# The third expert's gate weights are loaded into the dense ring during routing, with the row selection halved, waits filled with matmuls and the constants split

### Which function is being tuned?

```python
for l in range(2):
    h = modulate(rmsnorm(x, g_norm1[l]), mod[0], mod[1])
    p = h @ w_in[l]
    y = merge_branches((attention(p), gmlp(p), mlstm(p)), gates(p), w_branch[l], w_out[l])
    x = x + mod[2] * y
    h = modulate(rmsnorm(x, g_norm2[l]), mod[3], mod[4])
    eid, wt = hier_route(h, ...)            # group of 8, then the top 2 experts in it
    x = x + mod[5] * moe_experts(h, eid, wt, w_gate[l], w_up[l], w_down[l])
# expert e on its rows X (blocks):  (silu(X @ w_gate[e]) * (X @ w_up[e])) @ w_down[e]
# w_gate, w_up: 1024 x 512, w_down: 512 x 1024, float32: 2 MB each, 6 MB an expert
out = rmsnorm(x[latent], g_final)
```

### What was edited?

1. In both layers the gate weights of the third expert (e = 2) are loaded into the whole dense ring once the output projection is done; its gate product reads them there. The first two input loads of layer 1, which stood there, are issued after the gathers of combine.
2. In layer 0, the selection of the next rows is cut into tiles (0, 1) before the turn and (2, 3) after it, and moe_x stands in the middle of the down product. ScalarE copies the rows after the turned activation.
3. keep_clock issues matmuls whose results nothing reads: 4 before positions() in both layers, 1 at the start of moe, 2 at the start of moe1, 5 and 3 in combine. VectorE in combine does add_last(3) ahead of weigh(3).
4. At the start only the first 272 columns of the constants are loaded first; the rest (about 0.7 MB) and the small parameters come behind the first two input loads.

```diff
+            first = CONST["sel"][1]
+            sp.dma_start(consts[:, 0:first], consts_in[:, 0:first]).then_inc(s_const, 16)
...
                     for g in range(2):
                         load(base_in[0] + g, win[g])
+                    sp.dma_start(consts[:, first:], consts_in[:, first:]).then_inc(s_const, 16)
+                    sp.dma_start(small[:, n:], small_in[0][:, n:]).then_inc(s_small[0].sem, 16)
...
+                sp.wait_ge(*since(wo_mm[l], KC))
+                sp.dma_start(ring[:, :], w_gate[l * E + 2]).then_inc(third_full[l].sem, 16)
                 if l == 0:
...
-                    for g in range(2):
-                        load(base_in[1] + g, win[len(WIN) + g])
...
+                both(1, True)      # expert 2: up and down only
+                with sp.Fori(2, E // 2) as j:
+                    both(j)
...
                     sp.wait_ge(cb_g[NTILE - 1], 32)
+                    for g in range(2):
+                        load(base_in[1] + g, win[len(WIN) + g])
...
+            def keep_clock(n, b):
+                for i in range(n):
+                    mm(bank[b], ones, consts[:, 0:512])
...
                 def expert(j, s, last=False, first=False, third=False):
...
-                    moe_gate_up(s, w, mo_gu[l])
+                    moe_gate_up(s, w, mo_gu[l], cut(ring, 0, KC, FE) if third else None)
                     if not last:
                         wait_alone(pe, *since(mo_oh[l], e + 2))
-                        moe_rows(l, 1 - s, mo_xs[l])
+                        moe_rows(l, 1 - s, mo_xs[l], tiles=(0, 1))
...
                     moe_turn(s, mo_aT[l])
                     if not last:
+                        moe_rows(l, 1 - s, mo_xs[l], tiles=(2, 3))
+                    pe.wait_ge(dn_full[s], 16 * j + 16)
+                    wait_alone(pe, *since(mo_ac[l], e + 1))
+                    moe_down(s, w, mo_d[l], (0, 1))
+                    if not last:
                         wait_alone(pe, *since(mo_xk[l], e + 2))
                         moe_x(mo_xT[l])
-                    pe.wait_ge(dn_full[s], 16 * j + 16)
-                    wait_alone(pe, *since(mo_ac[l], e + 1))
-                    moe_down(s, w, mo_d[l])
+                    moe_down(s, w, mo_d[l], (2, 3))
...
                 pe.wait_ge(*since(cb_r[l], late_no["r1"]))
+                keep_clock(5, 4)
                 turn(3)
                 for i in range(NTILE):
                     sums(i)
+                keep_clock(3, 4)
...
                     h2_turn(l, i)
+                keep_clock(4, 2)
                 positions(l)
...
                 add_last(2, 5)
+                add_last(3, 6)
                 weigh(3)
-                add_last(3, 6)
...
-            pool.wait_ge(s_const, 16)
+            pool.wait_ge(s_const, 32)
```

More of the change, by code:

```diff
@@ L75 @@
 CONST, CONST_W = offsets([
-    ("ident", P), ("ones", P), ("tri_f", P), ("tri_b", P), ("tri_x", P), ("mask_f", P), ("mask_b", P), ("rot", P),
-    ("cos", LAT), ("sin", LAT), ("sel", 16), ("iota", BLK), ("thr", STEPS), ("slots", NBLK[1]), ("eps", 1)])
+    ("ident", P), ("ones", P), ("sel", 16), ("tri_f", P), ("tri_b", P), ("tri_x", P), ("mask_f", P), ("mask_b", P), ("rot", P),
+    ("cos", LAT), ("sin", LAT), ("iota", BLK), ("thr", STEPS), ("slots", NBLK[1]), ("eps", 1)])
 def constants():
@@ L462, in build @@
         n2_u = counted("n2_scaled", KC)
-        sh_st = counted("shift_rows_stored", 32)
-        sh_ld = counted("shift_rows_spread", 16)
+        sh_mv = counted("shift_rows_stored_and_spread", 48)
+        third_full = counted("third_gate_full", 16)
         ro_br = counted("ro_bias_sums", 1)
@@ L593, in _ @@
             sp.dma_start(small[:, 0:n], small_in[0][:, 0:n]).then_inc(s_head, 16)
-            sp.dma_start(consts[:, :], consts_in).then_inc(s_const, 16)
+            first = CONST["sel"][1]
+            sp.dma_start(consts[:, 0:first], consts_in[:, 0:first]).then_inc(s_const, 16)
             sp.dma_start(xT.rearrange("p c t -> p (c t)"), xt_in).then_inc(s_x, 16)
@@ L598, in _ @@
                 sp.dma_start(o.rearrange("p (g n) -> p g n", g=2), wmod[2 * i:2 * i + 2].rearrange("g p n -> p g n")).then_inc(first_full[i], 16)
-            sp.dma_start(small[:, n:], small_in[0][:, n:]).then_inc(s_small[0].sem, 16)
             for l in range(L):
@@ L629, in _, with both @@
                         sp.sem_inc(mo_st[l][s].sem, 16)
-                    for g in range(2):
-                        load(base_in[1] + g, win[len(WIN) + g])
                     sp.wait_ge(*since(ro_in[l], 1))
                     sp.dma_start(small[:, :], small_in[1]).then_inc(s_small[1].sem, 16)
-                with sp.Fori(1, E // 2) as j:
+                def both(j, third=False):
                     for s in range(2):
                         wait_alone(sp, *since(mo_gu[l], 2 * j + (s - 1)))
-                        expert(l, s, 2 * j + s, gu_full[s], dn_full[s], (0, 1))
+                        expert(l, s, 2 * j + s, gu_full[s], dn_full[s], (1,) if third and s == 0 else (0, 1))
                         wait_alone(sp, *since(mo_d[l], 2 * j + (s - 1)))
@@ L992, in block_bases, with moe_rows @@
                 mm(bank[2][:, E:2 * E], o, const("tri_f", E)[:, 0:E]).then_inc(ro_ob[l].sem, 1)
-            def moe_rows(l, s, done_, ready=None):
+            def moe_rows(l, s, done_, ready=None, tiles=range(NTILE)):
                 n = len(TILES[l])
-                for i, t in enumerate(TILES[l]):
+                for i in tiles:
+                    t = TILES[l][i]
                     if ready:
@@ L1002, in moe_rows @@
                                   hT[:, 4 * half:4 * half + 4, P * t:P * t + P], start=i == 0, stop=i == n - 1)
-                last.then_inc(done_.sem, 1)
+                if n - 1 in tiles:
+                    last.then_inc(done_.sem, 1)
             def moe_x(done_):
@@ L1009, in moe_x, with moe_gate_up @@
                 last.then_inc(done_.sem, 1)
-            def moe_gate_up(s, wA, done_):
+            def moe_gate_up(s, wA, done_, gate=None):
+                ws = (cut(wA, 0, KC, FE) if gate is None else gate, cut(wA, 4096, KC, FE))
                 for k in range(KC):
                     for half in range(2):
-                        last = mm(bank[1][64 * half:64 * half + 64, :], xgT[s][:, k, :], cut(wA, 4096 * half, KC, FE)[:, k, :],
+                        last = mm(bank[1][64 * half:64 * half + 64, :], xgT[s][:, k, :], ws[half][:, k, :],
                                   start=k == 0, stop=k == KC - 1)
@@ L1022, in moe_turn, with moe_down @@
                 last.then_inc(done_.sem, 1)
-            def moe_down(s, wA, done_):
+            def moe_down(s, wA, done_, ks=range(FE // P)):
                 dn = cut(wA, 8192, FE // P, D)
-                for k in range(FE // P):
+                for k in ks:
                     for half in range(2):
@@ L1030, in moe_down @@
                                   start=k == 0, stop=k == FE // P - 1)
-                last.then_inc(done_.sem, 1)
+                if FE // P - 1 in ks:
+                    last.then_inc(done_.sem, 1)
             def moe(l):
+                keep_clock(1, 0)
                 pe.wait_ge(*since(mo_oh[l], 1))
@@ L1038, in moe, with expert @@
                 moe_x(mo_xT[l])
-                def expert(j, s, last=False):
+                def expert(j, s, last=False, first=False, third=False):
                     e = 2 * j + s
                     w = (slotA, slotB)[s]
-                    pe.wait_ge(gu_full[s], 32 * j + 32)
+                    pe.wait_ge(gu_full[s], 32 * j + (16 if s == 0 and not first else 32))
+                    if third:
+                        pe.wait_ge(*since(third_full[l], 16))
                     wait_alone(pe, *since(mo_xc[l], e + 1))
-                    moe_gate_up(s, w, mo_gu[l])
+                    moe_gate_up(s, w, mo_gu[l], cut(ring, 0, KC, FE) if third else None)
                     if not last:
                         wait_alone(pe, *since(mo_oh[l], e + 2))
-                        moe_rows(l, 1 - s, mo_xs[l])
+                        moe_rows(l, 1 - s, mo_xs[l], tiles=(0, 1))
                     else:
@@ L1057, in expert @@
                     if not last:
+                        moe_rows(l, 1 - s, mo_xs[l], tiles=(2, 3))
[3 more added lines that the diff above has]
+                    if not last:
                         wait_alone(pe, *since(mo_xk[l], e + 2))
                         moe_x(mo_xT[l])
-                    pe.wait_ge(dn_full[s], 16 * j + 16)
-                    wait_alone(pe, *since(mo_ac[l], e + 1))
-                    moe_down(s, w, mo_d[l])
-                with pe.Fori(0, E // 2 - 1) as j:
+                    moe_down(s, w, mo_d[l], (2, 3))
+                expert(0, 0, first=True)
+                expert(0, 1)
+                expert(1, 0, third=True)
+                expert(1, 1)
+                with pe.Fori(2, E // 2 - 1) as j:
                     for s in range(2):
```

(29 more changed lines are left out.)

### What did one profiled run look like?

The page is one execution under the profiler, slowest core; times in us unless marked ns, Lnnn a source line. Parts: engine busy times, 40 slices in busy tenths (PEclk is TensorE's granted clock), DMA queues, the critical chain, the costliest instruction groups (busy, mean ns, idle before and its releaser), DMA issues.

```text
span 2153.0 us, 23630 instructions
## 1 busy us (share of the span) xinstructions
PE 2023.4 (94%) x9102; PEld 1080.1 (50%) x9102; DVE 754.0 (35%) x1708; ACT 411.5 (19%) x838; POOL 46.5 (2%) x69
## 2 busy tenths in 40 slices
PE   5999999999999999999999799999888999999997
PEld 2466444566445433333333448787777444444443
DVE  2795223375322311111111587234543321111113
ACT  4111223323001111111111311233301111011101
POOL 1110000000000000000000210000000000000000
PEclk8999999999999999999999899999899999999999
DMA  9863111110453699999999474331064799999995
GB/s 381 312 236 135 59 59 59 40 40 17 150 192 156 242 430 428 429 428 429 428 428 411 155 276 168 111 124 51 25 236 199 318 429 428 427 428 429 428 428 218
DMA packets 60191, 557.85 MB, mean 259 GB/s; under 512 B 6736, under 2 KB 6736, under 8 KB 25936
## 3 DMA queue, kind: packets, MB, share of 16 engines
q1 hardware_dynamic: 46224, 502.23, 56.7%
q0 software_dynamic: 13888, 54.55, 7.0%
HBM read 543.37 MB, written 13.39 MB: 259 GB/s over the span
## 4 chain that ended last, share of the span: by engine, by line
PE 86%; DMA 5%; DVE 5%; ACT 2%; issue 1%; POOL 0%; SPq 0%; DVEq 0%; ACTq 0%; POOLq 0%
PE psum L676 83%; PE psum L679 2%; DMA slotB<-w_up_dram 2%; DMA slotB<-wmod_dram 1%; DMA ring<-wbr_dram 1%; ACT mix L1379 1%; ACT slotA L1379 1%; DMA slotA<-crow_dram 1%; ACT slotB L1379 0%; DVE slotA L1921 0%; DVE slotA L1949 0%; DVE slotA L1780 0%; DVE xT L2443 0%; DVE slotA L1839 0%; DVE mix L1842 0%
## 5 line engine op out<-in xcount | busy, mean ns | idle before, releaser
L676 PE MATMUL psum<-hT,ring 128*128 128x512 f32 (+1 forms) x1664 | 586.3, 510 | 9.1 <-ACT hT L1379 6.5
L676 PEld LDWEIGHTS psum<-hT,ring 128*128 128x128 f32 x1664 | 315.6, 193 | 243.2 <-issue 223.0
L1379 ACT ACTIVATE mix<-psum 128x256 f32<-128x256 f32 (+1 forms) x225 | 114.0, 521 | 918.9 <-PE psum L676 895.4
L676 PE MATMUL psum<-slotA,mix 128*64 128x512 f32 x1024 | 229.6, 596 | 0.8 <-ACT mix L1379 0.8
L676 PE MATMUL psum<-slotB,mix 128*64 128x512 f32 x1024 | 229.5, 596 | 0.5 <-issue 0.5
L2239 DVE TENSOR_TENSOR mix<-mix,psum 64x512 f32<-64x512 f32 x64 | 44.2, 691 | 429.0 <-ACT mix L1379 429.0
L2261 DVE CUSTOM_DVE_ANT_0 slotB<-slotB,slotA 128x1024 f32<-128x1024 f32 x160 | 183.7, 1221 | 26.7 <-ACT slotA L1379 26.6
L676 PEld LDWEIGHTS psum<-slotA,mix 128*64 128x64 f32 x1024 | 71.0, 137 | 136.3 <-issue 136.3
L676 PEld LDWEIGHTS psum<-slotB,mix 128*64 128x64 f32 x1024 | 70.9, 137 | 136.2 <-issue 136.2
L676 PE MATMUL psum<-mix,ring 128*128 128x512 f32 (+1 forms) x384 | 128.6, 494 | 9.9 <-DMA ring<-wbr_dram 5.8
L676 PE MATMUL psum<-slotA 128*128 128x129 f32 (+3 forms) x624 | 104.8, 352 | 13.6 <-ACT slotA L1379 4.2
(11 more groups left out here) (233 smaller groups left out, 1637.1 us busy)
## 6 DMA issues: line engine op xcount, KB each, us to landing
slotA<-w_gate_dram SPq DMA_DIRECT2D x32, 2048.0 KB, 10.0
slotA<-w_up_dram SPq DMA_DIRECT2D x32, 2048.0 KB, 14.4
slotA<-w_down_dram SPq DMA_DIRECT2D x32, 2048.0 KB, 11.4
slotB<-w_gate_dram SPq DMA_DIRECT2D x32, 2048.0 KB, 9.9
slotB<-w_up_dram SPq DMA_DIRECT2D x32, 2048.0 KB, 14.4
slotB<-w_down_dram SPq DMA_DIRECT2D x32, 2048.0 KB, 11.4
ring<-win_dram SPq DMA_DIRECT2D x52, 1024.0 KB, 4.8
slotB<-wmod_t_dram POOLq DMA_DIRECT2D x40, 1024.0 KB, 7.0
```

What stands on the lines that cost most here:

```text
L676: return nc.tensor.matmul(o, a, b, start=start, stop=stop)
L1379: return nc.scalar.activation(o, i, f, bias=bias, scale=scale, accum_out=accum)
```

### How long did it take before?

| what | value |
|---|---|
| median of 3 runs | 2152.46 us (2151.23 to 2156.28) |
| the profiled execution: its time / its span | 2154.68 us / 2153.0 us |
| TensorE busy, share of the span | 2023.4 us, 94% |
| TensorE's share of the chain that ended last | 86% (DMA 5%, VectorE 5%, ScalarE 2%) |
| mean DMA rate / rate in both expert stages | 259 / 427 to 428 GB/s |
| granted clock 0 to 30 us, 30 to 60 us | 1.00, 0.77 |
| granted clock 687 to 712 us (routing, layer 0) | 0.66 |
| granted clock 1205 to 1215, 1215 to 1225 us (combine) | 0.87, 0.62 |
| granted clock 1640 to 1662 us (routing, layer 1) | 0.87 |
| granted clock in the expert loops | 1.00 |

### Faster or slower?

The edit hardly moved the run time (-0.42%).

The changed kernel takes 2144.61 us, median of 11 runs (2136.87 to 2148.86), beside 2152.58 us of the kernel before (median of 11, 2149.77 to 2156.28). The ratio is 0.9958, 95% interval 0.9949 to 0.9967: 9.0 us faster (7.1 to 11.0), outside the range of 2124 to 2142 us and less than half of the 20.5 us that were forecast. The profiled execution took 2147.59 us, with a span of 2145.9 us beside 2153.0 before.

What follows compares the result with a forecast made beforehand. In both expert stages TensorE was taken to set the pace, DMA at full rate beside it; 9 + 2.7 + 2.5 + 2.5 + 3.3 + 0.5 = 20.5 us gave 2132 us, range 2124 to 2142 us.

Steps and rivals of the forecast that it cites:

- The step that failed: Both expert stages: the third gate's 2 MB, loaded while DMA is slack, give back 4.9 us of DMA lead.
- Layer 0's experts: Halved row selection and split down product remove 0.40 us idling, add 0.1: 0.3 times 31 experts gives 9 us.
- Layer 1's last waits: End of layer 1: the last experts wait up to 1.15 us each for DMA; 4.9 us lead removes some 2.7.
- The filled waits: Warmer clock: 2.5 us at layer 1's first row selection, 2.5 in layer 0's routing, 3.3 in combine with earlier residual.
- The constants: Kernel start: splitting the constants' load gives perhaps 0.5 us, since crow's load stays behind the same bytes.
- The way to the other side: Layer 0's added edges lose 12 us, fillers delay routing and combine by 4: about 2158 us; chance of slower 0.04.

### Why was the prediction wrong?

The time went the way that was forecast and fell 2.6 us above the range. The change brought 9.0 us (ratio 0.9958, 0.9949 to 0.9967) where the sum of the prediction said 20.5.

The main causes of the measured gain are two, each measured by taking it out. With the old order in the experts of layer 0 the kernel took 2147.61 us, 0.9981 of before: the row selection cut in two halves and the split down product bring 4.9 us. Without the filling matmuls it took 2148.39 us, 0.9984 of before: they bring 5.6 us. The two together make 10.5 us, a little more than the whole (each is a difference of two ratios, and uncertain by some 3 us), and the third gate's load adds nothing: without it the ratio was 0.9952, with it 0.9958.

**The step that failed** is that the third gate's 2 MB, loaded while DMA is slack, "give back 4.9 us", in layer 0 "so it does not become the bound", in layer 1 as "4.9 us of lead" that removes the last waits. The bytes were counted, not the place in the stream where DMA gets them back. Each expert parity has one weight slot, and the next gate and up weights for it are issued only when its products are done. At expert 2 DMA is already as far ahead as the two slots allow: up weights land at most 13.7 us after their issue there and are used some 23 us after it. The load that it was spared there became idle DMA: 1.9 MB less were moved in the first 20 us of layer 0's stream, 1.8 MB less in that of layer 1, and no later load took the place. The decisive pair of runs loaded the same 2 MB at the same moment: as expert 2's weights they changed nothing, as expert 28's they gave 2136.16 us, a ratio of 0.9924 (0.9907 to 0.9941), 7.3 us more than the change. At expert 28 DMA is no longer at its cap but behind, with landings near 22 us after the issue, and the lead is kept to the end. So the place of this load makes about 7 of the 11.5 us by which the forecast was too high, uncertain by some 4; the terms below make the rest.

**Layer 0's experts, forecast 9 us, measured 5.43.** The prediction took away the 0.40 us of idling in each expert and added an estimate of 0.1 for one more change between operand shapes. The period went from 15.30 to 15.01 us, so the addition was 0.11, and this step held. But DMA can't go with it. Before the change up weights landed 13.1 to 14.4 us after their issue, all through the stage, and were needed 22.9 us after it (issued at 735.86, used at 758.72): a lead of 8.5 us, where the prediction read about 10 from the rate near 1181 us. Nothing was given back, and 31 times 0.29 us is more than 8.5. In the change the landing grew from at most 13.7 us near the start to 22.6 at the end, some 0.3 us an expert. It is the difference between the 15.3 us that one expert's 6.5 MB (three loads and a store) take at 427 GB/s and the period of 15.01. At expert 30, issued at 1142.54 and used at 1165.02, nothing was left of the lead. So the last two products were 0.18 and 0.29 us late, and the stores behind them held back the gathers, for which combine waited 2.28 us. With expert 28's gate weights in the ring the stage took 479.27 us, 8.3 under before: the 9 us less a wait of 0.67 us for VectorE ahead of the turn of the first expert, where before there was none. The Trainium skill's page "DMA: Bandwidth & Descriptors", section "Queues, rings and completion order", says that each DMA engine takes the descriptors of one queue's ring in order. By that rule a load lands late once work is piled up ahead of it, and the trace agrees with the landing of 22.6 us for 2 MB that landed in 7.6 when the queue was empty.

**Layer 1's last waits, forecast 2.7 us, measured none.** They stood at 0.42, 1.16 and 1.15 us. With the weights of expert 28 loaded ahead instead, they were gone and the stretch was 3.0 us shorter than in the kernel without an early load.

**The filled waits, forecast 2.5, 2.5 and 3.3 us.** The mechanism held and the sizes were somewhat large: routing of layer 0 gave 1.7 us (granted clock 0.86 from 687 to 712 us, before 0.66), combine 2.5 (its 64 passes took 7.42 us in place of 9.77; granted clock 1.00 from 1208 to 1218 us, without the fillers 0.66). The two input loads of layer 1 that were moved behind the gathers held nothing up there: the first dense product waits 1.82 us for ScalarE, before 4.40, and not for DMA. Routing of layer 1 differs between profiles: its first 16 passes, the first row selection, took 3.69 us in four kernels with the same fillers, 4.07 in a fifth, and 5.98 in the profile of the change, where 6.31 was the time before. So that profile shows 0.3 us of a gain that is 2.2 to 2.6 us in the others. The Trainium skill's page "TensorE: Matmul & The Clock Gate", section "What's actually happening", says that a throttled clock is the default and that activity releases it. By that rule matmuls in a wait keep the clock, and the traces agree where the granted clock was 1.00 with the fillers and 0.66 without; the 5.98 us shows that the same fillers do not do it in every execution.

**The constants, forecast 0.5 us gained.** That crow, the load of the conditioning rows for which TensorE stalls in the input projection, stays behind the same bytes held: it landed at about 55.6 us before and 56.3 in the change. No gain came of it. The profile has the start 2.63 us later; two kernels with the constants in one piece came out 2.4 and 1.5 us faster than the same kernels with the split, with intervals that overlap. A cost is possible, not shown.

**The way to the other side**, added edges that cost 0.4 us more per expert than the wait they remove, did not occur: the period fell by 0.29 us. Its time of about 2158 us comes out only if the other gains of 11.5 us stay and the 4 us of delay come off them; with these gains gone, as the prediction words it, the 12 us would give about 2165.

### What carries over to other kernels?

Before crediting an early load with lead, look at what caps the lead: with one slot per parity DMA can't be further ahead than the slots allow, and relief counts only where the stream is behind its cap, so put it near the end of a stage in which DMA loses ground on each step. When an engine that runs level with a saturated DMA is made faster, compare issue to landing with issue to use at the end of the stage, and follow the stores and gathers behind it as well. A filler is worth the clock that it keeps only if the products behind it are on the path; judge it from several executions.

### What did the runs show of the hardware?

TensorE's clock behind a stall does not follow from the stall's length alone in these traces. Near 60 us TensorE waits for ScalarE, which has waited for the load of the conditioning rows (crow). The 96 passes of layer 0's input projection that stand behind that wait, the same code in all eight kernels, took, by the length of the wait ahead of them:

| wait, us | 2.26 | 2.60 | 3.14 | 3.67 | 3.96 | 4.16 | 4.99 | 5.20 |
|---|---|---|---|---|---|---|---|---|
| 96 passes, us | 41.44 | 41.44 | 41.44 | 44.36 | 41.44 | 43.13 | 43.36 | 42.89 |

Up to 3.14 us nothing was lost, above it between 0 and 2.9 us, the most behind one of the shorter waits. Where time was lost the granted clock between 60 and 65 us was 0.50, the lower of its two levels of 1.2 and 2.4 GHz, or 0.66 to 0.68, a mean of both; it was 1.00 where none was. This alone makes up to 2.9 us between these profiles. The spread of the changed kernel's 11 runs, 12 us beside 6.5 before, may come in part from here and from the routing of layer 1; only one of the eleven was profiled, so that is not shown.
